# Expert stages of a two-block transformer kernel: one more unit of weights, loaded in four pieces into idle memory, the first two refills in halves, and changed counts of idle products

## The chip, the cores and the metric

The kernel runs on one core of a Trainium2 chip, and the metric is the device time of one execution in microseconds (us). The median of three runs before the change is 2097.29 us. TensorE (PE in the views) does the matrix products, VectorE (DVE) and ScalarE (ACT) the elementwise work, GpSimd (POOL) little, and SyncE (SP) issues nearly all transfers from HBM. The transfers of SP go through one queue that is spread over 16 DMA engines.

## The reference, cut to what matters

Two blocks follow one another on 256 tokens of width 1024. The first has two layers, each a mixer (attention beside a short convolution) and a mixture of experts; the second has two layers of feed-forward, mixer, feed-forward. The change is in the two expert stages and in one feed-forward's entry:

```
group = argmax(x @ w_rg + b_rg)                 # one of 4 groups
top 2 of the 8 experts of that group, gates = softmax of the two logits * p(group)
y[token] = sum over its 2 experts of
           gate * ((silu(x @ w_gate[e]) * (x @ w_up[e])) @ w_down[e])
# w_gate[e], w_up[e]: 1024 x 512, w_down[e]: 512 x 1024, 32 experts in each of 2 layers, float32
```

Each layer's experts hold 32 x 3 matrices of 2 MB (2048 KB), 201 MB a stage, and all of them are read.

## The kernel before

The program is one sequence of stages in the order of the list `STAGES`: mix0, moe0, mix1, moe1, final, ffn00, pool, ffn01, ffn10, nsa, ffn11. Every engine has its own program, written out by hand, and they meet at semaphores; nothing is reordered by a scheduler.

**Units and slots.** An expert stage (`moe0`, `moe1`) works on pairs of experts, 16 pairs. A pair needs six units of 2 MB, in the order of `PAIR`: gate of both experts, up of both, down of both. Units are numbered i = 0 to 95 through the stage, so pair p takes the units 6p to 6p + 5. They go into `SLOTS` = 10 slots of 16 KB per partition: six in the buffer `ring` and four in `work`; the last is called `SPARE`. `slot_order` says which slot unit i takes: unit i has slot i modulo 10 in that list, and so waits for the use of unit i - 10. Unit 0 takes `SPARE`.

**SP's program.** In the middle of the mixer before, `spare_load` issues unit 0. Further units follow in `moe_loads` as the mixer lets slots go: units 1 and 2, then 3 to 5, 6 and 7, 8 and 9. From unit 10 on `refill` waits, at the first unit of each two, for the signal that the two units ten places before have been read: `gate_done`, `up_done` or `down_done`. TensorE gives one `gate_done` behind all 32 gate products of a pair, one `up_done` behind the 32 up products, and two `down_done` in the down products. So units 10 and 11 wait for gate_done of pair 0, 12 and 13 for its up_done, 14 and 15 for its down_done. A wait on SP holds up everything behind it in SP's program.

**TensorE's program.** `moe` makes transposes, the router's products, and then a chain of small steps with VectorE that chooses experts. Between them stand idle products (`keep_clock`, results are not used). After the ranks comes `experts`: `gather`, and `one_pair` for each pair: `wide` for gate (bank 4), `wide` for up (bank 5), the products that add the pair before into the result (`combine`), four transposes, `gather` for the next pair, and `down`. `wide` waits for both units of its two experts before its first product.

**Idle products elsewhere.** `transpose_x` transposes x in two halves of tokens; between the halves it puts idle products, 13 in ffn01 and 7 in ffn10, nsa and ffn11.

Of the kernel before, what the change touches and what calls it, by code (L numbers as in the profile page):

```python
# [7 lines left out]
F32 = mybir.dt.float32  # L8
# [6 lines left out]
P = 128  # L15
SEQ, D = 256, 1024
TT = SEQ // P
KT = D // P
# [14 lines left out]
RING = 6  # L33
SLOTS = 10
SPARE = SLOTS - 1
HALF = 2048
# [93 lines left out]
def build(nc, a, out, stages):  # L130
    ctx = ExitStack()
    with ctx:
# [35 lines left out]
        oT_low = sb("oT_low", [P, 4, SEQ], F32R)  # L168
        gate_raw = nc.alloc_sbuf_tensor_at("gate_raw", [P, KT * 48], F32, offset=nc.sbuf_base - 4 * 4 * SEQ)
# [241 lines left out]
        y_low = nc.alloc_sbuf_tensor_at("y_low", [P, 2, 512], F32R, offset=marks_at + 4 * SEQ)  # L411

# [114 lines left out]
        def _(sp):  # L527
# [56 lines left out]
            def fill(l, i, pair):  # L584
                which, e = PAIR[i % 6]
                r = slot_order(l)[i % SLOTS]
                sp.dma_start(slot_of(r, 4 if which == "down" else KT), expert_src(l, 2 * pair + e, which)) \
                    .then_inc(M.loaded[r], 16)

            def spare_load(l):  # L590

                wait_free(SPARE)
                fill(l, 0, 0)

            def moe_loads(l):
                order = slot_order(l)
# [8 lines left out]
                for i in range(1, SLOTS):  # L605
                    if order[i] < RING:
                        wait_free(order[i])
                    elif order[i] == RING:
                        sp.wait_ge(S.out_made, w.to(S.out_made, 7))
                        w.past(S.out_made)  # L610
                    fill(l, i, i // 6)
                with sp.Fori(0, 2) as q:
                    w.enter(q, {M.gate_done: 5, M.up_done: 5, M.down_done: 10})
                    for i in range(SLOTS, 4 * SLOTS):
                        refill(i, q * 5 + i // 6)
                    w.leave(2)
                for i in range(7 * SLOTS, 6 * PAIRS):
                    refill(i, i // 6)

                left = {"gate": 1, "up": 1, "down": 2}  # L620
                for i in range(6 * PAIRS - SLOTS, 6 * PAIRS):
                    which, e = PAIR[i % 6]
                    r = order[i % SLOTS]
# [112 lines left out]
        def _(pool):  # L736
# [27 lines left out]
            for i, (st, src) in enumerate(gains):  # L764
                if stages[st] == "pool" and stages[gains[i - 1][0]] == "pool":
# [6 lines left out]
                    pool.wait_ge(S.part_loaded, 32)  # L772
# [14 lines left out]
        def _(pe):  # L787
# [31 lines left out]
            def transpose_x(name, bank):  # L819

                for t in range(TT):
# [10 lines left out]
                    if t == 0 and name in ("ffn01", "ffn10", "nsa", "ffn11"):  # L832
                        keep_clock(13 if name == "ffn01" else 7)
# [187 lines left out]
            def experts(s, f, passes, y_high, where, period):  # L1021
# [10 lines left out]
                def wide(bank, slots, halves=False):  # L1032

                    for r in slots:
                        pe.wait_ge(s.loaded[r], f.to(s.loaded[r], 16))
                    for k in range(KT):
                        if halves and k % 4 == 0:
                            pe.wait_ge(s.x_made, f.to(s.x_made))
                        for e in range(2):
                            last = pe.matmul(PS[e * CAP:(e + 1) * CAP, bank, :], xs[:, k, e * CAP:(e + 1) * CAP],  # L1040
                                             slot_of(slots[e], KT)[:, k, :], start=(k == 0), stop=(k == KT - 1))
# [55 lines left out]
                one_pair(0)  # L1097
                one_pair(1)
                each = {s.onehot: 1, s.x_made: 2, s.marks_made: 1, s.y_made: 2, s.h_made: 1, s.onehot_g: 1, s.hT_made: 1}
                per = {signal: n_ * period for signal, n_ in each.items()}  # L1100
                for p in range(period):
# [18 lines left out]
            def moe(l):  # L1120
# [14 lines left out]
                keep_clock(10)  # L1135
# [10 lines left out]
                order = slot_order(l)  # L1146
                past_more = experts(M, w, PAIRS, y_high[l], lambda p: [order[(6 * p + j) % SLOTS] for j in range(6)], 5)
# [419 lines left out]
        def _(act):  # L1567
# [188 lines left out]
            def experts(s, f, passes, y_high):  # L1756
# [18 lines left out]

                take_x()
# [130 lines left out]
            def nsa():  # L1907
# [43 lines left out]
                act.wait_ge(S.part_loaded, 48)  # L1951
# [870 lines left out]
```

## Time and profile before

| | us |
|---|---|
| median of 3 runs | 2097.29 |
| lowest, highest | 2096.09, 2098.92 |
| profiled execution, its own time | 2099.31 |
| span of its trace | 2097.5 |
| TensorE busy, share of the span | 2042.4, 97% |
| DMA, mean of the span | 286 GB/s |
| moe0, first gate product to last down product | 126.5 to 567.4 |
| moe1, the same | 686.0 to 1128.6 |

How it is read: the profiled execution took 2099.31 us, of which 2097.5 us are the span of its trace, and 1.8 us lie around it. The median of the three runs is 2.0 us below that execution. Times of a stage are counted from the span's start. TensorE's 97% include idle products and do not say that TensorE is the limit everywhere: the chain of work that ended last passes through transfers at the end of both expert stages.

### The profile page before, as it was taken

The numbers are of one execution on the slowest core, as the hardware profiler recorded it, in microseconds if no ns is written. First come the engines' busy times: TensorE is split into PE (matmuls) and PEld (weight loads), VectorE is DVE, ScalarE is ACT, GpSimd is POOL, SyncE is SP. The second block draws the span as 40 slices with busy tenths as digits, with TensorE's granted clock in tenths as the row PEclk, the third lists the DMA queues.
The fourth block names the chain that finished last, engine by engine and source line by source line (L and its number), as shares of the span: only waits on it lengthen the run. The fifth ranks groups of instructions, "written<-read, shape, count | busy, mean of one in ns | idle before, by whom it ended". The sixth has DMA issues, their size and how long they took to land.

```text
span 2097.5 us, 29206 instructions
## 1 busy us (share of the span) xinstructions
PE 2042.4 (97%) x12371; PEld 1443.2 (69%) x12371; DVE 875.0 (42%) x1244; ACT 695.5 (33%) x972; POOL 29.3 (1%) x36
## 2 busy tenths in 40 slices
PE   8999999999999999999998999999999999999998
PEld 7854444444487444444445999899989988758998
DVE  5831111111277111111115556655575567456555
ACT  4521111111253111111114333533343345454333
POOL 1100000000000000000000001000000000000000
PEclk9999999999999999999999999999999999899999
DMA  8689999999947999999999552745366334604620
GB/s 285 240 376 427 429 427 428 429 429 427 411 167 307 377 427 427 429 429 428 427 429 402 192 195 95 280 160 198 130 223 240 104 129 162 241 1 163 239 100 20
DMA packets 117642, 599.25 MB, mean 286 GB/s; under 512 B 6459, under 2 KB 22075, under 8 KB 92972
## 3 DMA queue, kind: packets, MB, share of 16 engines
q1 hardware_dynamic: 115186, 592.01, 70.2%
q0 software_dynamic: 1952, 5.78, 0.9%
q8 instruction: 74, 1.21, 0.2%
q14 instruction: 20, 0.16, 0.0%
q10 hardware_dynamic: 410, 0.09, 0.0%
HBM read 596.81 MB, written 1.05 MB: 285 GB/s over the span
## 4 chain that ended last, share of the span: by engine, by line
PE 81%; DMA 12%; DVE 6%; issue 1%; ACT 1%; ACTq 0%; SPq 0%; DVEq 0%
PE PS L1214 22%; PE PS L1040 15%; PE PS L1228 9%; PE PS L1053 9%; DMA ring<-in_w_expert_up 7%; PE PS L1027 4%; DMA work<-in_w_expert_up 4%; PE PS L886 3%; PE PS L1063 2%; PE PS L938 2%; PE PS L1352 2%; PE PS L1240 2%; PE PS L1541 1%; PE PS L1171 1%; DVE ring_r L2160 1%; DMA ring<-in_nsa_cmp_wv 1%
## 5 line engine op out<-in xcount | busy, mean ns | idle before, releaser
L1573 ACT ACTIVATE split<-ring 128x2048 fp32r<-128x2048 f32 x132 | 253.1, 1920 | 402.6 <-PE PS L1214 268.8
L1040 PE MATMUL PS<-ring,xs 128*64 128x512 f32 x1216 | 367.2, 596 | 9.2 <-DMA ring<-in_w_expert_up 5.0
L2118 DVE TENSOR_TENSOR split<-ring,split 128x2048 fp32r<-128x2048 f32 x132 | 304.2, 2304 | 167.8 <-ACT split L1573 162.7
L1214 PE MATMUL PS<-hT_high,split 128*128 128x256 f32 x2560 | 329.2, 281 | 0.5 <-DVE split L2118 0.5
L1214 PEld LDWEIGHTS PS<-hT_high,split 128*128 128x128 f32 x2560 | 316.5, 189 | 3.5 <-DVE split L2118 0.6
L1040 PE MATMUL PS<-work,xs 128*64 128x512 f32 x832 | 285.0, 601 | 7.7 <-DMA work<-in_w_expert_up 4.1
L1040 PEld LDWEIGHTS PS<-ring,xs 128*64 128x64 f32 x1216 | 118.4, 138 | 183.3 <-issue 183.3
L1228 PE MATMUL PS<-split,ffn_hid 128*128 128x512 f32 x864 | 202.6, 390 | 0.0
L2381 DVE TENSOR_TENSOR work<-PS,work 128x512 f32<-128x512 f32 x32 | 22.1, 692 | 389.5 <-PE PS L1040 389.5
L1228 PEld LDWEIGHTS PS<-split,ffn_hid 128*128 128x128 f32 x864 | 159.7, 188 | 31.7
L1214 PE MATMUL PS<-hT_low,split 128*128 128x256 f32 x1280 | 178.3, 282 | 0.0
L1040 PEld LDWEIGHTS PS<-work,xs 128*64 128x64 f32 x832 | 90.4, 139 | 127.6 <-issue 127.3
L2387 DVE SCALAR_TENSOR_TENSOR y_low<-PS,work,y_high 128x512 fp32r<-128x512 f32 x64 | 48.0, 751 | 307.1 <-ACT y_high L1774 307.1
L1053 PE MATMUL PS<-ring,work 128*64 128x512 f32 x576 | 170.0, 595 | 0.0
L1214 PEld LDWEIGHTS PS<-hT_low,split 128*128 128x128 f32 x1280 | 163.6, 189 | 0.0
L1053 PE MATMUL PS<-work 128*64 128x512 f32 x448 | 141.7, 595 | 0.1
L1573 ACT ACTIVATE work<-PS 128x512 f32<-128x512 f32 (+2 forms) x81 | 43.2, 548 | 294.6 <-PE PS L1080 277.1
L1027 PE MATMUL PS<-work,hp 128*128 128x128 f32 x1024 | 119.7, 275 | 0.5 <-DVE work L2360 0.5
L1027 PEld LDWEIGHTS PS<-work,hp 128*128 128x128 f32 x1024 | 116.8, 192 | 1.3 <-issue 1.3
L1774 ACT ACTIVATE y_high<-PS,work 128x512 fp32r<-128x512 f32 x64 | 44.0, 687 | 186.3 <-PE PS L1053 186.3
L1053 PEld LDWEIGHTS PS<-ring,work 128*64 128x64 f32 x576 | 51.7, 137 | 74.2 <-issue 72.0
L1053 PEld LDWEIGHTS PS<-work 128*64 128x64 f32 x448 | 43.4, 137 | 57.5 <-issue 56.0
(329 smaller groups left out, 2139.5 us busy)
## 6 DMA issues: line engine op xcount, KB each, us to landing
ring<-in_w_expert_gate SPq DMA_DIRECT2D x38, 2048.0 KB, 26.3
ring<-in_w_expert_up SPq DMA_DIRECT2D x38, 2048.0 KB, 25.6
ring<-in_w_expert_down SPq DMA_DIRECT2D x36, 2048.0 KB, 27.3
work<-in_w_expert_down SPq DMA_DIRECT2D x28, 2048.0 KB, 27.3
work<-in_w_expert_gate SPq DMA_DIRECT2D x26, 2048.0 KB, 29.0
work<-in_w_expert_up SPq DMA_DIRECT2D x26, 2048.0 KB, 23.3
ring<-in_ffn_w_gate SPq DMA_DIRECT2D x20, 2048.0 KB, 8.0
ring<-in_ffn_w_up SPq DMA_DIRECT2D x20, 2048.0 KB, 8.6
```

The costliest lines, as they stand in the source:

```text
L886: last = pe.matmul(PS[:, bank, (c % 2) * SEQ:(c % 2 + 1) * SEQ], wv[:, k, c * P:(c + 1) * P], hx[:, k, :], start=(n_ == 0 and k == 0), sto ...
L938: last = pe.matmul(PS[:, bank + h, :], src[:, c, t * P:(t + 1) * P], wv[:, c, h * 512:(h + 1) * 512], start=(n_ == 0 and c == 0), stop=(n_ ...
L1027: last = pe.matmul(PS[:, 6 + b, (k % 4) * P:(k % 4 + 1) * P], hp[:, t, k * P:(k + 1) * P], EB.OH[:, t, :], start=(t == 0), stop=(t == 1))
L1040: last = pe.matmul(PS[e * CAP:(e + 1) * CAP, bank, :], xs[:, k, e * CAP:(e + 1) * CAP], slot_of(slots[e], KT)[:, k, :], start=(k == 0), st ...
L1053: last = pe.matmul(PS[e * CAP:(e + 1) * CAP, 6 + c, :], EB.hT[:, k, e * CAP:(e + 1) * CAP], slot_of(slots[e], 4)[:, k, c * 512:(c + 1) * 512],
L1063: last = pe.matmul(PS[:, 2 * t + c, :], marks[:, t * P:(t + 1) * P], y[:, c, :], start=(start and y is y_high), stop=False, skip_group_che ...
L1214: last = pe.matmul(PS[:, bank, ft * SEQ:(ft + 1) * SEQ], split_cols(b, kind, part)[:, k, ft * P:(ft + 1) * P], hx[:, k, :], start=(n_ == 0 ...
L1228: last = pe.matmul(PS[:, 2 * t + c, :], ffn_hid[:, b % 2, hpart, ft, t * P:(t + 1) * P], wv[:, ft, c * 512:(c + 1) * 512], start=(b == 0 a ...
L1573: return act.activation(o, i, ACT.Copy)
L1774: act.activation(y_high[:, c, :], PS[:, 6 + c, :], ACT.Copy, scale=EB.gs[:, 0:1]).then_inc(s.y_high, 1)
L2118: v.tensor_tensor(at[:, 1], src, at[:, 0], ALU.subtract).then_inc(S.w_low, 1)
L2387: v.scalar_tensor_tensor(y_low[:, c, :], PS[:, 6 + c, :], EB.gs[:, 0:1], y_high[:, c, :], ALU.mult, ALU.subtract).then_inc(s.y_made, 1)
```

## The change

The constant `EXTRA` names an eleventh place. It is no slot: it is made of four pieces of memory of 4 KB per partition that are idle when an expert stage begins (the upper half of `hT`, the buffer `once` that lies over `oT_low`, one half of `gB`, and `y_room`, which lies over `y_low`). It takes unit 2 (`ONCE` = 2, up of the first expert of pair 0) once in each stage, and is used for nothing afterwards in it. `SPARE` moves to the end of the order of slots, and `spare_load` now issues unit 10 into it. Units 0 and 1 take the slots that were those of 1 and 2. From unit 3 on every unit has the slot that it had.

SP issues the four pieces of unit 2 behind unit 9, as soon as the router's products are done (`routed`) and both halves of the normed input are written (`h_ready`). Units 11 and 12 are then issued in halves: the first halves at a new signal of TensorE behind the first 16 of pair 0's 32 gate products, the second halves behind the last. Unit 13 alone waits for up_done of pair 0, and from unit 14 on all is as before. In pair 0 TensorE's up products wait for all four pieces. `keep_clock(10)` ahead of the ranks becomes 14, and the 13 idle products in ffn01's `transpose_x` become 7. Two counts on `part_loaded` go up by 128 for the eight pieces.

```diff
+EXTRA, ONCE = SLOTS, 2
+        once = nc.alloc_sbuf_tensor_at("once", [P, D], F32, offset=nc.sbuf_base - 4 * 4 * SEQ)
+        y_room = nc.alloc_sbuf_tensor_at("y_room", [P, D], F32, offset=marks_at + 4 * SEQ)
+        def once_parts(l):
+            return [p.rearrange("p (k n) -> p k n", k=2) for p in
+                    (hT[:, 4:8, :].rearrange("p a b -> p (a b)"), once[:, :], gB[:, l, :], y_room[:, :])]
...
-            return [SPARE, r[1], r[1] + 3] + list(range(RING, SPARE)) + [r[0], r[0] + 3, r[2], r[2] + 3]
+            return [r[1], r[1] + 3] + list(range(RING, SPARE)) + [r[0], r[0] + 3, r[2], r[2] + 3, SPARE]
+        def slot_for(l, i):
+            return EXTRA if i == ONCE else slot_order(l)[(i - (i > ONCE)) % SLOTS]
...
             def spare_load(l):
                 wait_free(SPARE)
-                fill(l, 0, 0)
+                fill(l, SLOTS, SLOTS // 6)
...
+                sp.wait_ge(S.routed, w.to(S.routed))
+                sp.wait_ge(S.h_ready, w.to(S.h_ready, 2))
+                piece = expert_src(l, ONCE % 2, PAIR[ONCE][0])
+                for j, to in enumerate(once_parts(l)):
+                    sp.dma_start(to, piece[:, 2 * j:2 * j + 2, :]).then_inc(S.part_loaded, 16)
+                for part in range(2):
+                    sp.wait_ge(M.gate_done, w.to(M.gate_done))
+                    for i in (SLOTS + 1, SLOTS + 2):
+                        fill(l, i, i // 6, part)
+                sp.wait_ge(M.up_done, w.to(M.up_done))
+                fill(l, SLOTS + 3, (SLOTS + 3) // 6)
+                first = SLOTS + 4
...
-                        keep_clock(13 if name == "ffn01" else 7)
+                        keep_clock(7)
...
                     for r in slots:
-                        pe.wait_ge(s.loaded[r], f.to(s.loaded[r], 16))
+                        if r == EXTRA:
+                            pe.wait_ge(S.part_loaded, f.to(S.part_loaded, 64))
+                        else:
+                            pe.wait_ge(s.loaded[r], f.to(s.loaded[r], 16))
...
+                        if halves and parts and k == 3:
+                            last.then_inc(s.gate_done, 1)
...
-                keep_clock(10)
+                keep_clock(14)
```

SP's program at moe0's entry before the change, from the last two of the first ten units on (`gate_done_moe` and the like are the signals of the expert stage; 128x4096 is a whole unit; an ISA row sets a register):

```order
L587 DMA ring<-in_w_expert_up 128x4096 [waits y_done] x2
L612 UNCONDITIONAL_BRANCH
L612 ISA
L587 ISA [waits gate_done_moe]
L587 DMA work<-in_w_expert_down 128x4096
L587 ISA
L587 DMA ring<-in_w_expert_down 128x4096
L587 ISA [waits up_done_moe]
L587 DMA ring<-in_w_expert_gate 128x4096
L587 ISA
L587 DMA work<-in_w_expert_gate 128x4096
L602 ISA
```

The same place of the changed kernel, up to the first wait for down_done:

```order
L603 DMA ring<-in_w_expert_up 128x4096 [waits y_done] x2
L632 DMA hT<-in_w_expert_up 128x1024 [waits h_ready,routed]
L632 DMA once<-in_w_expert_up 128x1024
L632 DMA gB<-in_w_expert_up 128x1024
L632 DMA y_room<-in_w_expert_up 128x1024
L603 DMA ring<-in_w_expert_down 128x2048 [waits gate_done_moe]
L603 DMA ring<-in_w_expert_gate 128x2048
L603 DMA ring<-in_w_expert_down 128x2048 [waits gate_done_moe]
L603 DMA ring<-in_w_expert_gate 128x2048
L603 DMA work<-in_w_expert_gate 128x4096 [waits up_done_moe]
L641 UNCONDITIONAL_BRANCH
L603 ISA [waits down_done_moe]
```

Between the last of the first units and the wait for down_done stood four whole units; now there stand the four pieces of unit 2, the halves of units 11 and 12, and unit 13.

TensorE's program at pair 0 of moe0 before the change, where the up products begin (`xs` is the gathered input; the name before it is where the weights lie):

```order
L1040 MATMUL PS<-work,xs 64x512 [waits x_made_moe]
L1040 MATMUL PS<-ring,xs 64x512
...
L1040 MATMUL PS<-ring,xs 64x512 [waits ring_loaded6_moe,ring_loaded4_moe]
L1040 MATMUL PS<-work,xs 64x512
L1040 MATMUL PS<-ring,xs 64x512
```

And of the changed kernel at the same place:

```order
L1076 MATMUL PS<-ring,xs 64x512 [waits x_made_moe]
L1076 MATMUL PS<-ring,xs 64x512 x7
L1076 MATMUL PS<-hT,xs 64x512 [waits ring_loaded6_moe,part_loaded]
L1076 MATMUL PS<-work,xs 64x512
L1076 MATMUL PS<-hT,xs 64x512
```

The up products of pair 0 waited for two early units; now they wait for `part_loaded`, the pieces that were issued last.

## Rows read from the trace of the kernel before

**Rows 1.** The page: rate of DMA in 40 slices, and the chain by engine.
```profile
GB/s 285 240 376 427 429 427 428 429 429 427 411 167 307 377 427 427 429 429 428 427 429 402 192 195 95 280 160 198 130 223 240 104 129 162 241 1 163 239 100 20
...
PE 81%; DMA 12%; DVE 6%; issue 1%; ACT 1%; ACTq 0%; SPq 0%; DVEq 0%
```

**Rows 2.** The chain that ended last: start us, us, what; moe0, then moe1.
```profile
126.52 13.91 PE PS L1040 x64
...
152.86 13.73 PE PS L1040 x64
...
179.99 13.73 PE PS L1040 x64
...
491.62 8.78 PE PS L1040 x32
...
550.36 7.09 PE PS L1040 x32
...
685.97 13.91 PE PS L1040 x64
```

**Rows 3.** Timeline of TensorE: start us, us, instruction, idle before and its releaser.
```profile
491.62 0.62 PE L1040 MATMUL PS<-work,xs 128*64 128x512 f32 x1 [2.71 <-DMA ring<-in_w_expert_up]
...
550.36 0.61 PE L1040 MATMUL PS<-ring,xs 128*64 128x512 f32 x1 [2.02 <-DMA work<-in_w_expert_up]
...
1020.82 7.50 PE L1040 MATMUL PS<-work,xs 128*64 128x512 f32 x26 [2.04 <-DMA work<-in_w_expert_up]
...
1110.02 1.08 PE L1040 MATMUL PS<-ring,xs 128*64 128x512 f32 x1 [2.25 <-DMA work<-in_w_expert_up]
```

**Rows 4.** Windows: stretch, length, busy us (x) of five engines, granted clock, DMA share, GB/s.
```profile
490.00:496.00 6.00, 4.38 (x14) 1.68 (x16) 0.00 (x0) 0.00 (x0) 0.00 (x0) 0.72 1.01 431
...
548.00:551.00 3.00, 0.97 (x6) 0.40 (x6) 0.00 (x0) 0.60 (x1) 0.00 (x0) 1.00 1.03 437
```

**Rows 5.** Timeline of SP's issues: units 8 and 9, 10, 14 and 15; moe1 last.
```profile
108.27 0.80 SPq L587 DMA_DIRECT2D ring<-in_w_expert_up  x2
...
133.74 0.35 SPq L587 DMA_DIRECT2D work<-in_w_expert_down  x1
...
152.90 0.81 SPq L587 DMA_DIRECT2D work<-in_w_expert_up  x2
...
712.35 0.81 SPq L587 DMA_DIRECT2D work<-in_w_expert_up  x2
```

**Rows 6.** By tile, moe0: issue to landing of units 8 and 9; 10; 14 and 15.
```profile
DMA to landing us min/median/max: 17.9/20.1/22.4
...
DMA to landing us min/median/max: 8.0/8.0/8.0
...
DMA to landing us min/median/max: 9.1/11.3/13.6
```

**Rows 7.** By tile, moe1: the same three, the first pair issued from 667.7 on.
```profile
DMA to landing us min/median/max: 18.7/21.2/23.6
...
DMA to landing us min/median/max: 7.9/7.9/7.9
...
DMA to landing us min/median/max: 8.9/11.1/13.3
```

**Rows 8.** Windows: a stretch of 4 KB packets alone, then one of expert weights.
```profile
609.00:612.00 3.00, 3.00 (x27) 3.00 (x26) 0.85 (x3) 2.98 (x10) 0.00 (x0) 1.00 1.03 423
...
160.00:163.00 3.00, 3.00 (x18) 1.00 (x16) 0.00 (x0) 0.37 (x1) 0.00 (x0) 1.00 1.01 431
```

**Rows 9.** Timeline around idle products: ahead of moe0's ranks, in ffn01, in ffn10.
```profile
116.68 2.14 PEld L816 LDWEIGHTS PS<-ident_r 128*128 128x128 f32 x10 [0.21 <-DVE work L2432]
...
120.17 0.30 PEld L1138 LDWEIGHTS PS<-work,cst 128*128 128x128 f32 x2 [1.35 <-DVE work L2446]
...
1343.16 1.29 DVE L2092 SCALAR_TENSOR_TENSOR x<-hp,small,x 128x1024 f32<-128x1024 f32 x1
...
1344.87 1.03 PEld L828 LDWEIGHTS PS<-cst,x 128*128 128x128 f32 x8
...
1536.16 0.86 PEld L828 LDWEIGHTS PS<-cst,x 128*128 128x128 f32 x8 [1.08 <-DVE x L2092]
```

More of the change, by code:

```diff
@@ L582, in pair_loads, with fill @@
                     sp.dma_start(dst, expert_src(l, e0 + e, which)).then_inc(s.loaded[r], 16)
-            def fill(l, i, pair):
+            def fill(l, i, pair, part=None):
                 which, e = PAIR[i % 6]
-                r = slot_order(l)[i % SLOTS]
-                sp.dma_start(slot_of(r, 4 if which == "down" else KT), expert_src(l, 2 * pair + e, which)) \
-                    .then_inc(M.loaded[r], 16)
+                r, k = slot_for(l, i), 4 if which == "down" else KT
+                to, piece = slot_of(r, k), expert_src(l, 2 * pair + e, which)
+                if part is not None:
+                    rows_ = slice(part * k // 2, (part + 1) * k // 2)
+                    to, piece = to[:, rows_, :], piece[:, rows_, :]
+                sp.dma_start(to, piece).then_inc(M.loaded[r], 16)
             def spare_load(l):
                 wait_free(SPARE)
-                fill(l, 0, 0)
+                fill(l, SLOTS, SLOTS // 6)
             def moe_loads(l):
-                order = slot_order(l)
                 def refill(i, pair):
@@ L622, in moe_loads @@
                     which, e = PAIR[i % 6]
-                    r = order[i % SLOTS]
+                    r = slot_for(l, i)
                     if r < RING or (r == SPARE and l == 0):
@@ L1019, in mixer, with experts, weights @@
                     w.past(S.loaded[MIX_RAW[l][j % 3]], 16)
-            def experts(s, f, passes, y_high, where, period):
+            def experts(s, f, passes, y_high, where, period, parts=None):
+                def weights(r, k):
+                    return parts[k // 2][:, k % 2, :] if r == EXTRA else slot_of(r, KT)[:, k, :]
                 def gather():
@@ L1097, in experts @@
                 one_pair(0)
+                if parts:
+                    for r in (where(1)[5], where(2)[0]):
+                        f.past(s.loaded[r], 16)
                 one_pair(1)
@@ L1100, in experts @@
                 per = {signal: n_ * period for signal, n_ in each.items()}
-                for p in range(period):
+                for p in range(2, 2 + period):
                     for r in where(p):
@@ L1145, in moe @@
                 pe.wait_ge(S.h_ready, w.to(S.h_ready, 2))
-                order = slot_order(l)
-                past_more = experts(M, w, PAIRS, y_high[l], lambda p: [order[(6 * p + j) % SLOTS] for j in range(6)], 5)
+                past_more = experts(M, w, PAIRS, y_high[l], lambda p: [slot_for(l, 6 * p + j) for j in range(6)], 5,
+                                    once_parts(l))
                 pe.wait_ge(S.flag_ready, w.to(S.flag_ready))
@@ L1774, in one_pair @@
                         act.activation(y_high[:, c, :], PS[:, 6 + c, :], ACT.Copy, scale=EB.gs[:, 0:1]).then_inc(s.y_high, 1)
+                if s is M:
+                    f.past(s.gate_done)
                 take_x()
```

26 lines of the change are left out of this document (14 added, 12 removed).

## The prediction

> **What bounds the kernel now.** I read the page first. The DMA line stands at 427 to 429 GB/s from the third to the tenth slice and again through moe1, and the chain gives DMA 12% of the span [rows 1]. The chain in order of time comes next. In the middle of moe0 pairs follow one another at 152.86 and 179.99, 27.1 us apart, with nothing but TensorE in the chain; at the end the up products start at 491.62 and 550.36, 58.7 us for two pairs, 29.4 each [rows 2]. That is the price of a pair's six units: units 8 and 9, issued at 108.27 and 0.4 us later, land after 17.9 and 22.4 us, so 126.2 and 131.1, 4.9 us apart [rows 5, 6]; six are 29.4. TensorE lives on the stock of units at first, DMA falls back by 2.3 us a pair, and at the end the stage waits for DMA: 2.71 and 2.02 us in moe0, 2.04 and 2.25 in moe1 [rows 3]. So the end of an expert stage is the moment at which DMA is through, and it moves by exactly what DMA gains or loses at the entry.
>
> At the entry DMA does stand still. Unit 9 lands at 131.1, and unit 10 is issued only at 133.74, behind gate_done of pair 0 [rows 5, 6]. It lands 8.0 us after its issue, 3.1 more than a unit takes in a full queue: a start out of rest costs that. In moe1 unit 9 was issued at 668.1 and lands at 691.7, and unit 10 needs 7.9 [rows 7]. This gap is what the change is about.
>
> **The eleventh unit: the count.** What matters for the end is how many units have been issued before each wait. Before: 10 at the entry, 2 at gate_done and 2 at up_done, so 14 ahead of down_done of pair 0, which lets 14 and 15 go. After: 11 at the entry, 2 in halves, 1 at up_done: again 14. The eleventh place isn't used again, so unit 13 alone follows up_done. From unit 14 on both kernels issue at the same signals. The question is only when unit 14 lands. Before, DMA is still at work when down_done comes: 14 is issued at 152.90 and lands after 9.1 us, at 162.0; from rest it would take 8.0 [rows 5, 6]. In moe1 it is 712.35 + 8.9 = 721.25, and from rest 7.9 [rows 5, 7]. After, the 14 units are through early (131.1 + 4 x 4.9 = 150.7), DMA rests until down_done, and unit 14 lands 8.0 after its issue. The gap isn't closed, it is moved behind up_done. So the gain is at most 9.1 - 8.0 = 1.1 us in moe0 and 8.9 - 7.9 = 1.0 in moe1, and only if TensorE's down_done isn't later. The halves bring units 11 and 12 forward, but they end in the same rest, and are worth nothing.
>
> **A new wait on TensorE.** Unit 2 was among the first to land. Now it is the last of eleven and is needed second. The queue is full from 109 on, so the early issue of the pieces (about 115) doesn't help: unit 2 lands one unit behind unit 9. Its packets are 4 KB instead of 16. A stretch of 4 KB packets moved 423 GB/s at a share of 1.03, one of expert weights 431 at 1.01 [rows 8]: 423/1.03 = 411 against 427, 4% or 0.2 us a unit. That makes 131.1 + 5.1 = 136.2 in moe0, and 691.7 + 5.1 = 696.8 in moe1. TensorE is ready for up half way through its 64 products of 13.91 us: 126.52 + 6.95 = 133.5 and 685.97 + 6.95 = 692.9 [rows 2]. The stall is **2.7 us in moe0 and 3.9 us in moe1**. Behind it are queued the up products, the transposes, the gather and the down products of pair 0, and so up_done and down_done; SP's refills and the whole queue wait for those. ScalarE's work on the gate lies in the stall, but up's own path is as long as before.
>
> **What the stall does to the clock.** At the stages' ends stalls of 2.71, 2.04 and 2.25 us were each followed by a stretch at half clock (of its two levels, 2.4 and 1.2 GHz, the lower: 0.72 on average in 490 to 496), one of 2.02 us was not [rows 3, 4]. The 32 products behind the first took 8.78 us, those behind the last of moe0 7.09 [rows 2]: 1.7 us. Two stalls longer than nearly all of these should mostly pay this: 1.7 each. Bounds: 0 and 1.7.
>
> **Sum.** moe0: 2.7 + 1.7 - 1.1 = +3.3. moe1: 3.9 + 1.7 - 1.0 = +4.6. TensorE's own pairs shift by more (4.4 and 5.6) than DMA, but the waits at the end take that up. From unit 16 on the signals come while DMA has work, as before.
>
> **Idle products.** Ahead of the ranks ten weight loads take 2.14 us from 116.68, so end at 118.82, and the next instruction waits 1.35 us for VectorE until 120.17 [rows 9]. Four more are 0.86 us and end at 119.7, 0.5 ahead: cost 0. Without that cover they would cost 0.86 a stage. They hold up a clock that the windows of that stretch have at full speed, so gain 0. In ffn01 x is ready at 1343.16 + 1.29 = 1344.45, and the transposes start at 1344.87; in ffn10, with 7, they wait 1.08 us and start as x comes [rows 9]. So 7 in ffn01 gain 0.3 to 0.4; the bound above is a clock that falls, +1.7, but ffn10 has that very wait and no fall. I take -0.3.
>
> The sum is +3.3 + 4.6 - 0.3 = **+7.6 us**. It is a difference, so it is added to the median of 2097.29 (the profiled execution, 2099.31, had one fall of the clock on its path at moe1's end, and lies 2.0 higher): **2104.9 us**.
>
> **A rule of the skill.** The stretch of 4 KB packets loses 4% [rows 8]. The Trainium skill (DMA: Bandwidth & Descriptors, Bandwidth) says to batch transfers to 1 MiB or more for at least 75% of peak, and its table has 1 MB at 78%. By this the pieces of 512 KB would be a bad size. By it, at 78%, unit 2 would take 4.9 / 0.78 = 6.3 us, an estimate from that page and the 4.9 of the trace. The trace speaks against it where transfers stand in a full queue, since the fixed part of one is hidden by the next; it would matter if the engines had to come to rest between pieces.
>
> **Rivals.**
> *The clock holds.* The stalls are as computed, but one of them or both leave the clock alone, as 2.02 us did [rows 3]. Then the sum is 5.9 or 4.2: 2103.2 or 2101.5.
> *Unit 2 is in time.* If the pieces overtake, or the tail of the queue is uneven and shorter than its last landing says, the stall is under 1.1 us. Without any stall: -1.1 - 1.0 - 0.3 = -2.4, 2094.9. For it: landing is the slowest of 16 engines. Against: the last landings are evenly 4.9 to 5.4 apart. This is the side that isn't slower; it decides at a stall of 1.1 us.
> *The gap is closed for good.* Without the rest, unit 10 would land at 131.1 + 4.9 = 136.0 instead of 133.74 + 8.0 = 141.7, and at 696.6 instead of 701.1 in moe1: 5.7 and 4.5. If all that reached the end the time would be 2097.3 - 10.2 - 0.3 = 2086.8. It needs down_done before DMA is through with 14 units, at 150.7; before it came at 152.90. The count speaks against it.
> *Small pieces cost more.* The engines could come to rest between pieces. A rest costs 3.1 us [rows 6]; if the four pieces of unit 2 pay half of one between them, each stage is 1.5 later: 2107.9 (with a whole one in each, 2111.1). Against: rows 8. By the table of the Trainium skill named above it would be 6.3 - 5.1 = 1.2 us a stage, an estimate.
>
> **How the numbers follow.** Forecast with the clock falling at both stalls 0.45; clock holding once or twice 0.29; unit 2 in time 0.11; gap closed 0.08; small pieces 0.07. What this kernel's measurement can tell from no change is about 0.2%, 4.2 us: below 2093.1 is faster, above 2101.5 slower. Slower: 0.45 + 0.07 + three quarters of 0.29 = 0.74. Faster: 0.08 and a little, 0.09. Same: 0.17. The range leaves out the two better rivals (0.19): low 2099.5, since at the ends of the stages the clock can also fall once more or less (1.7), and high 2108.5.
>
> **What the profile will show.** DMA busy without a break from 109 to about 150, then a rest of 5 us or more until pair 0's down_done. The first up product of pair 0 waits 2 to 3 us for `part_loaded` in moe0 and 3 to 4.5 in moe1, and half clock behind it. Unit 14 about 8 us from issue to landing. The first gate product unmoved at 126.5, the last down product of moe0 near 570.7. In ffn01 a wait of 1 us ahead of the second transposes. It is wrong if TensorE doesn't wait at pair 0, or if unit 14 is issued before DMA is through; then the time is 2095 or less.

## The result and the profile after

The changed kernel takes 2106.69 us (median of 14 runs, 2101.34 to 2109.76). The kernel before, run beside it on the same chip, takes 2099.64 us (14 runs, 2096.09 to 2102.19); its first three runs, on which the prediction stood, had a median of 2097.29. The ratio is 1.0031, 95% interval 1.0023 to 1.0040: slower by 7.0 us, where 7.6 were forecast. The profiled execution has a span of 2102.3 us and a time of its own of 2104.21.

The page of the changed kernel, rate of DMA in 40 slices and the chain by engine, beside [rows 1]:

```profile
GB/s 290 236 354 415 428 427 428 427 428 428 415 164 305 352 428 427 428 428 428 427 428 407 225 200 64 282 184 200 107 243 235 94 135 170 241 1 161 240 100 20
...
PE 79%; DMA 14%; DVE 5%; ACT 1%; issue 0%; SPq 0%; ACTq 0%; DVEq 0%
```

DMA holds 14% of the chain instead of 12%, and the third and fourth slices (105 to 210 us, the entry of moe0) moved less than before: 354 and 415 GB/s against 376 and 427. The change was to take a rest out of DMA, and the rate at the entry fell.

The chain in order of time (start us, us, what), pairs 0 and 1 of moe0, the end of moe0, the same of moe1; beside [rows 2]:

```profile
115.53 21.08 DMA y_room<-in_w_expert_up
136.66 8.44 PE PS L1076 x32
...
157.53 13.73 PE PS L1076 x64
...
564.75 7.10 PE PS L1091 x32
...
680.16 20.55 DMA y_room<-in_w_expert_up
700.76 7.11 PE PS L1076 x32
...
720.30 13.73 PE PS L1076 x64
...
1128.45 7.10 PE PS L1091 x32
```

The last piece of unit 2, `y_room`, is now on the chain in both stages, ahead of pair 0's up products. Pair 1 starts at 157.53 instead of 152.86, so 4.7 us later.

TensorE's timeline of the changed kernel (start us, us, instruction, idle before and its releaser): pair 0's first up product in each stage, a product behind it at full clock, then waits at the stages' ends, beside [rows 3]:

```profile
136.66 1.11 PE L1076 MATMUL PS<-hT,xs 128*64 128x512 f32 x1 [3.91 <-DMA y_room<-in_w_expert_up]
...
139.76 0.59 PE L1076 MATMUL PS<-once,xs 128*64 128x512 f32 x1
...
436.58 7.09 PE L1076 MATMUL PS<-ring,xs 128*64 128x512 f32 x32 [0.97 <-DMA ring<-in_w_expert_up]
...
465.95 8.78 PE L1076 MATMUL PS<-work,xs 128*64 128x512 f32 x32 [2.05 <-DMA work<-in_w_expert_up]
...
700.76 0.64 PE L1076 MATMUL PS<-hT,xs 128*64 128x512 f32 x1 [2.14 <-DMA y_room<-in_w_expert_up]
...
999.54 7.09 PE L1076 MATMUL PS<-ring,xs 128*64 128x512 f32 x32 [1.18 <-DMA ring<-in_w_expert_up]
```

The stall is there in both stages, 3.91 and 2.14 us. Behind the first a product takes 1.11 us instead of 0.59: the lower of the two levels. Behind the second it doesn't. The same waits of the kernel before show what reached the stages' ends:

```profile
432.15 7.09 PE L1040 MATMUL PS<-ring,xs 128*64 128x512 f32 x32 [1.20 <-DMA ring<-in_w_expert_up]
...
991.46 7.09 PE L1040 MATMUL PS<-ring,xs 128*64 128x512 f32 x32 [1.10 <-DMA ring<-in_w_expert_up]
```

436.58 against 432.15 is +4.4 us, 999.54 against 991.46 is +8.1. Both are moments at which a unit lands and TensorE had been waiting, so DMA was 4.4 us late in moe0 and 3.7 more in moe1. At the very end of moe1 the kernel before had a half clock on its path (up products of 8.71 us at 1110.02) and the changed one had not, which leaves +6.9 for the last down products (1128.45 against 1121.51), and +7.0 at the next stage's first long group of products (1155.62 against 1148.61). At the end of the span only +4.8 of it is left (2102.3 against 2097.5): 0.6 is gained by 1365.55 (before 1359.11), most of it in ffn01, and 1.7 in nsa, where a group of 72 products of TensorE took 14.06 us before (at 1786.18) and 12.45 now. The granted clock there was 0.76 on average before (1786 to 1800) and is 0.87 now (1792 to 1805). The group takes 14.06 in both profiles of the kernel before, 12.45 and 12.46 in those of the changed kernel, and 14.07 in `e1_pieces_first`; why isn't shown. So the profiled executions are 4.9 us apart and the medians 7.0, and the +7.0 at 1155 is no confirmation of the 7.0 of the medians.

SP's issues of the changed kernel, beside [rows 5]: units 8 and 9, the last piece of unit 2, unit 13, units 14 and 15, and 14 and 15 of moe1:

```profile
107.48 0.80 SPq L603 DMA_DIRECT2D ring<-in_w_expert_up  x2
...
115.53 0.43 SPq L632 DMA_DIRECT2D y_room<-in_w_expert_up  x1
...
145.12 0.33 SPq L603 DMA_DIRECT2D work<-in_w_expert_gate  x1
157.75 0.89 SPq L603 DMA_DIRECT2D work<-in_w_expert_up  x2
...
720.57 1.24 SPq L603 DMA_DIRECT2D work<-in_w_expert_up  x2
```

Issue to landing, one line of code in a stretch: units 8 and 9, 13, 14 and 15, 16 and 17 of moe0, then 8 and 9, 14 and 15 of moe1, beside [rows 6, 7]:

```profile
DMA to landing us min/median/max: 19.1/21.4/23.7
...
DMA to landing us min/median/max: 8.7/8.7/8.7
...
DMA to landing us min/median/max: 7.9/10.1/12.3
...
DMA to landing us min/median/max: 11.0/13.7/16.3
...
DMA to landing us min/median/max: 18.6/20.9/23.2
...
DMA to landing us min/median/max: 8.1/10.1/12.1
```

Units 16 and 17 of moe0 in the kernel before:

```profile
DMA to landing us min/median/max: 12.0/14.3/16.5
```

Windows of the changed kernel (busy us of five engines, granted clock, DMA share, GB/s):

```profile
132.00:136.00 4.00, 0.75 (x4) 0.00 (x0) 0.00 (x0) 0.60 (x1) 0.00 (x0) 1.00 1.03 421
...
144.00:148.00 4.00, 3.10 (x23) 2.17 (x20) 1.45 (x3) 0.60 (x1) 0.00 (x0) 1.00 0.62 168
...
152.00:156.00 4.00, 4.00 (x20) 1.29 (x18) 0.75 (x1) 0.69 (x1) 0.00 (x0) 1.00 0.02 4
156.00:160.00 4.00, 4.00 (x22) 1.35 (x20) 1.47 (x5) 1.97 (x2) 0.00 (x0) 1.00 0.38 78
```

The kernel before rested between units 9 and 10. From its trace, a stretch of that rest and one in which the changed kernel now rests:

```profile
132.00:136.00 4.00, 4.00 (x22) 1.35 (x20) 0.00 (x0) 0.60 (x1) 0.00 (x0) 1.00 0.39 90
...
152.00:156.00 4.00, 4.00 (x20) 1.29 (x18) 1.65 (x5) 1.97 (x2) 0.00 (x0) 1.00 0.97 414
```

So the old rest is gone, and two new ones are there: from 152 to about 158, behind unit 13, which was foreseen, and a short one in 144 to 148 ahead of unit 13, which was not. While TensorE waits for the last piece, in 132 to 136, DMA is at full rate (421 GB/s): the stall is not a rest of DMA.

### The profile page after: what moved, and what is told of

Its sections match the earlier page's. It is cut to its first block, busy times and chain, and to the rows that moved or that the text cites. A ratio compares the mean times of both kernels' runs of the same rounds, so it can differ in the third digit from the quotient of the medians.

```text
span 2102.3 us, 29264 instructions
## 1 busy us (share of the span) xinstructions
PE 2045.8 (97%) x12373; PEld 1443.4 (69%) x12373; DVE 874.7 (42%) x1244; ACT 695.4 (33%) x972; POOL 29.0 (1%) x36
## 4 chain that ended last, share of the span: by engine, by line
PE 79%; DMA 14%; DVE 5%; ACT 1%; issue 0%; SPq 0%; ACTq 0%; DVEq 0%
PE PS L1255 22%; PE PS L1076 15%; PE PS L1269 9%; PE PS L1091 9%; DMA ring<-in_w_expert_up 7%; PE PS L1060 4%; DMA work<-in_w_expert_up 4%; PE PS L915 3%; PE PS L1101 2%; PE PS L967 2%; DMA y_room<-in_w_expert_up 2%; PE PS L1393 2%; PE PS L1281 2%; PE PS L1582 1%; PE PS L1212 1%; DVE ring_r L2203 1%
## 5 line engine op out<-in xcount | busy, mean ns | idle before, releaser
L1076 PE MATMUL PS<-ring,xs 128*64 128x512 f32 x1216 | 353.1, 598 | 9.2 <-DMA ring<-in_w_expert_up 7.6
L1076 PE MATMUL PS<-work,xs 128*64 128x512 f32 x800 | 271.1, 604 | 4.9 <-DMA work<-in_w_expert_up 4.1
L1076 PEld LDWEIGHTS PS<-ring,xs 128*64 128x64 f32 x1216 | 113.5, 138 | 183.9 <-issue 183.6
## 6 DMA issues: line engine op xcount, KB each, us to landing
ring<-in_w_expert_up SPq DMA_DIRECT2D x36, 2048.0 KB, 26.6
work<-in_w_expert_up SPq DMA_DIRECT2D x26, 2048.0 KB, 23.2
```

## Experiments

Each is the kernel before or the changed one with one edit. Ratios are against the kernel before, run beside them, with 95% intervals.

### The two originals once more

Two runs set the scale for all others: the kernel before under another name (`c1_before_again`) and the changed kernel once more (`c2_after_again`).

> The kernel before itself, as if it were an experiment. Two edits that by their profiles should move nothing or 0.6 us (idle products alone 0.999, late gather alone 0.9988) came out 2 us faster. Expected by the theory that this is scatter between programs and chips: ratio 1.000 with an interval that covers 0.999. If it comes out at 0.999 the comparison itself leans by so much, and all ratios shift by it; if it is 1.000 with a narrow interval, the two small gains are real and have a cause that was not foreseen.

> The changed kernel itself again, for a second profile: its stalls at pair 0 were 3.9 and 2.1 us, with the clock falling behind the first alone. Expected: ratio 1.003; waits for the pieces of 2 to 4 us in both stages; the clock falls behind those that lie so in most cases; DMA loses 3 to 5 us more a stage than before between the first expert unit's issue and the end of pair 1.

Measured: 2098.21 us, 0.9988 [0.9978, 0.9998], and 2107.72 us, 1.0033 [1.0023, 1.0044]. An identical program came out 0.12% lower than its twin. The comparison leans by about that much (the control was measured in one set of runs and is used for all, so this is itself good to 0.1% only), so a ratio of 0.999 here is no gain, and the changed kernel is slower by 0.43 to 0.45% when it is set against this control. In `c2_after_again` the stalls, from TensorE's timeline, are

```profile
135.80 0.64 PE L1076 MATMUL PS<-hT,xs 128*64 128x512 f32 x1 [2.03 <-DMA y_room<-in_w_expert_up]
...
698.91 0.64 PE L1076 MATMUL PS<-hT,xs 128*64 128x512 f32 x1 [2.33 <-DMA y_room<-in_w_expert_up]
```

and neither is followed by half clock (0.64, not 1.11). This execution's own time was 2102.34 us, the lowest of its nine runs, and the profiled execution of the first 14 (2104.21) was the fourth from below. So the two profiles of the changed kernel show its faster executions.

### The pieces ahead of units 8 and 9, or between them

```diff
 # e1_pieces_first: the changed kernel with
-                for i in range(SLOTS):
+                for i in range(8):
                     if i != ONCE:
...
                 for j, to in enumerate(once_parts(l)):
                     sp.dma_start(to, piece[:, 2 * j:2 * j + 2, :]).then_inc(S.part_loaded, 16)
+                entry(8)
+                entry(9)
```

> The changed kernel, with the four pieces of unit 2 issued ahead of units 8 and 9 instead of behind them. They should land near 126 in moe0, 7 us before TensorE needs them; units 8 and 9 land near 131 and 136 and are needed near 159. Theory (a new wait, and a gap that is only moved): TensorE does not wait at pair 0, DMA still rests between about 150 and down_done of pair 0, unit 14 lands 8 us after its issue. The end moves by -1.1, -1.0 and -0.3 against the kernel before: 2.4 us faster than before, ratio 0.9989, some 9 us faster than the changed kernel. Rival (the gap is closed for good and the wait of TensorE had eaten it): 10 us faster than before, ratio 0.995. Rival (small pieces or halves slow DMA): no faster than before, with units taking over 5.1 us each in the entry.

Measured: 2096.69 us, 0.9984 [0.9975, 0.9993], 10.0 us less than the changed kernel. Its chain and two of its windows:

```profile
125.69 13.91 PE PS L1082 x64
...
152.03 13.73 PE PS L1082 x64
...
549.37 8.78 PE PS L1082 x32
...
560.94 7.04 PE PS L1097 x32
...
1120.51 7.10 PE PS L1097 x32
```

```profile
148.00:152.00 4.00, 4.00 (x22) 1.43 (x20) 0.75 (x1) 0.69 (x1) 0.00 (x0) 1.00 0.17 74
152.00:156.00 4.00, 4.00 (x22) 1.29 (x19) 1.65 (x5) 1.97 (x2) 0.00 (x0) 1.00 0.70 221
```

TensorE's 64 products of pair 0 run through in 13.91 us as in the kernel before: the stall is gone, and with it all of the slowdown. The last down products start at 560.94 and 1120.51, against 564.75 and 1128.45 in the changed kernel. In moe0 that is no earlier than in the kernel before (560.33), but there the clock stands between: the last up products, which start when their unit lands, start at 549.37 against 550.36 [rows 2], 1.0 us earlier, and then take 8.78 us at half clock against 7.09. And 0.8 of that 1.0 is TensorE's earlier first gate product (125.69 against 126.52). In moe1 the last up products start at 1110.62 against 1110.02, and the kernel before has the half clock behind them. Counted from the first gate product of the stage to the start of the last up products it is 423.7 us here and 423.8 before in moe0, 424.1 and 424.1 in moe1. No gain of the eleventh unit is seen in this profile. The windows say why: DMA rests in 148 to 154, behind unit 13, exactly where the count puts it. The rest was moved, and hardly shortened.

`e9_pieces_ahead_of_9` is the same with the pieces between units 8 and 9 (`range(9)`, and `entry(9)` alone behind them).

> The changed kernel with the four pieces of unit 2 issued between units 8 and 9: one place earlier in the queue than in the change, two places later than in the run with the pieces first. They then land one unit earlier, near 131.6 in moe0, and TensorE is ready for up near 132.7 to 133.5. Theory (the stall is the difference of these two times and nothing else): no wait of more than a few tenths at pair 0, no fall of the clock behind it, the time of the run with the pieces first, ratio 0.9984. Rival (a wait for pieces costs by being split over four transfers or by coming late in the queue, in any place): between the two, near 1.000.

Measured: 2097.28 us, 0.9986 [0.9977, 0.9995], and no wait at pair 0. One place further ahead in the queue, 4.9 us, is enough. The pieces are the same four transfers into the same places, so the stall is not the price of splitting the unit: it comes from the place of unit 2 behind unit 9.

### How much of it is the clock

```diff
 # e4_idle_in_stall: the changed kernel with
+                    if p == 0 and parts:
+                        keep_clock(10, 5)
                     wide(5, slots[2:4]).then_inc(s.up_done, 1)
```

> The changed kernel with 10 idle products (about 2.1 us) of TensorE ahead of pair 0's up products, so that the wait for the last piece is filled in part. Theory (the stall costs 2.1 to 3.9 us by itself and about 1.4 to 1.7 more where the clock falls behind it): the wait for the pieces is no shorter in all, but no stretch at half clock follows it, and the time is 1.5 to 3 us below that of the changed kernel, ratio to before near 1.002. Rival (the clock has no part in it): the same time as the changed kernel, ratio 1.003. If the idle products are longer than the stall in one stage, it is later there by the difference.

Measured: 2102.74 us, 1.0014 [1.0006, 1.0023], 4.0 us less than the changed kernel, or 3.6 by the ratios (0.0017). TensorE's timeline:

```profile
135.56 0.64 PE L1076 MATMUL PS<-hT,xs 128*64 128x512 f32 x1 [0.46 <-DMA y_room<-in_w_expert_up]
...
700.27 0.64 PE L1076 MATMUL PS<-hT,xs 128*64 128x512 f32 x1 [1.16 <-DMA y_room<-in_w_expert_up]
```

Ten idle products stand where TensorE would have waited, and no half clock follows. The pieces land when they land: the up products start at 135.56 and 700.27 here, at 136.66 and 700.76 in one profile of the changed kernel, at 135.80 and 698.91 in the other. The edit doesn't bring the unit earlier, so the clock is the likeliest reason for the 3.6 to 4.0 us, 1.8 to 2.0 a stage, and the 1.7 of the forecast would fit. It is argued and not shown. The two profiles of the changed kernel have one fall behind four stalls, and it cost 1.3 us, while a gain of 1.8 a stage asks for a fall at nearly every stall. These two profiles are of faster executions, so they don't rule that out. The profile of this run shows no gain: its last down products of moe1 start at 1129.22, later than in both (1128.45, 1126.41), since the up products ahead of them fell to half clock. And the size is loose: the intervals 1.0006 to 1.0023 and 1.0023 to 1.0040 touch.

### The parts alone

`e2_halves_alone` is the kernel before with units 10 and 11 in halves, `e3_idle_alone` the kernel before with the new numbers of idle products, `e8_pieces_first_whole` is `e1_pieces_first` without the halves.

```diff
 # e3_idle_alone: the kernel before with
-                        keep_clock(13 if name == "ffn01" else 7)
+                        keep_clock(7)
...
-                keep_clock(10)
+                keep_clock(14)
```

```diff
 # e2_halves_alone: the kernel before with
+                for part in range(2):
+                    sp.wait_ge(M.gate_done, w.to(M.gate_done))
+                    for i in (SLOTS, SLOTS + 1):
+                        fill(l, i, i // 6, part)
```

```diff
 # e8_pieces_first_whole: e1_pieces_first with
-                for part in range(2):
-                    sp.wait_ge(M.gate_done, w.to(M.gate_done))
-                    for i in (SLOTS + 1, SLOTS + 2):
-                        fill(l, i, i // 6, part)
+                sp.wait_ge(M.gate_done, w.to(M.gate_done))
+                for i in (SLOTS + 1, SLOTS + 2):
+                    fill(l, i, i // 6)
```

> The kernel before, with only units 10 and 11 issued in halves (first halves behind the first 16 gate products of pair 0). Ten slots, unit 2 early, no new wait. Theory (what counts is that DMA is through with 14 units just before down_done): DMA starts 3.5 us earlier, is through near 153.5, and unit 14 lands at most 1.1 us earlier in moe0 and 1.0 in moe1: 2.1 us faster than before, ratio 0.999, as much as the eleventh unit and the halves together without the stall. Rival (earlier refills bring all of their 3.5 us a stage to the end): 7 us faster, ratio 0.9967.

> The kernel before with only the counts of idle products changed: 14 instead of 10 ahead of the ranks in both expert stages, 7 instead of 13 in ffn01. Theory: the four more are covered by VectorE's chain, cost 0; ffn01 gains 0.3 us. Ratio 0.9999, no difference that can be measured. Rival (they hold up the ranks): 0.9 us a stage, +1.8 us; the profile would show the first gate product later against the router's last product.

> The kernel with the pieces ahead of units 8 and 9, but units 11 and 12 whole behind gate_done of pair 0, as the refills were before. Theory: DMA has work until 136, gate_done comes at 132.6, so the queue doesn't run dry there, and the rest ahead of down_done is the same: same time as with halves, ratio 0.9984, unit 14 issued at the same distance from the first gate product. Rival (the halves bring a part of the gain): slower by 1 us or more a stage, 0.9995.

Measured: 2097.00 us, 0.9986 [0.9977, 0.9994]; 2098.64 us, 0.9990 [0.9982, 0.9999]; 2098.08 us, 0.9986 [0.9975, 0.9997]. All three lie within 0.0002 of the control at 0.9988. The idle products are worth nothing that can be measured. The halves alone move half of the rest, as two windows of `e2_halves_alone` show:

```profile
128.00:132.00 4.00, 4.00 (x20) 1.29 (x18) 0.00 (x0) 0.06 (x1) 0.00 (x0) 1.00 0.47 127
...
152.00:156.00 4.00, 4.00 (x22) 1.29 (x19) 1.65 (x5) 1.97 (x2) 0.00 (x0) 1.00 0.67 193
```

There are now two rests where there was one, and the time is the same. With the eleventh unit in place the halves add nothing either: 0.9984 with them, 0.9986 without, and unit 14 is issued 26.6 us behind the first gate product in both (125.69 and 152.25; 129.10 and 155.66).

### An earlier down_done

If the rest sits between up_done and down_done, an earlier down_done should shorten it. In pair 0 the gather for pair 1 (32 products, 3.57 us) stands ahead of the down products; these runs put it behind them. Then ScalarE copies its result later, and pair 1 starts no earlier. The same edit lets pair 1's gate products begin on the first half of the gathered input, as pair 0's do (not in the cut below).

```diff
 # e5_both_gather_late: e1_pieces_first, and e6_gather_late: the kernel before, with
-                    if not last_pair:
+                    late = s is M and p == 0
+                    if not last_pair and not late:
                         pe.wait_ge(s.onehot, f.to(s.onehot))
                         gather()
                     pe.wait_ge(s.hT_made, f.to(s.hT_made))
-                    return down(slots[4:6], last_pair)
+                    hint = down(slots[4:6], last_pair, late)
+                    if late:
+                        pe.wait_ge(s.onehot, f.to(s.onehot))
+                        gather(0)
+                    return hint
```

> The kernel with the pieces ahead of units 8 and 9, and in pair 0 of both expert stages the gather for pair 1 (32 products, 3.6 us) behind the down products instead of ahead of them, in two banks of PSUM that are idle there. Down products then start as soon as ScalarE has copied the turned h, and down_done of pair 0 comes 2.5 to 3 us earlier, at about 149.4 in moe0, when DMA is just getting through with 14 units (150). Theory (the gap had only been moved behind up_done; the end goes with the landing of the units behind it): the rest of DMA ahead of unit 14 nearly disappears, with the 3.1 us that a start out of rest costs; a new short rest may come ahead of unit 16, which waits for gate_done of pair 1. 2.5 to 5 us a stage less than with the pieces first alone, so 2087 to 2092, ratio 0.994 to 0.9965. Rival (pair 0's down_done does not matter, the change of place in the queue was all): same as pieces first alone, ratio 0.9984.

> The kernel before with only the late gather in pair 0. down_done of pair 0 comes 2.5 to 3 us earlier, as in the run beside it. Theory: DMA is still at work on units 10 to 13 until about 156.7, so unit 14 lands when it did (about 162 in moe0), and nothing moves at the stages' ends: ratio 1.000, within 1 us of before. Rival (TensorE's own path through pair 0 is what counts, or an earlier down_done is worth its time anywhere): 5 to 6 us faster, ratio 0.9973.

> The kernel with ten slots and units 10 and 11 in halves, with the late gather in pair 0: no eleventh unit. DMA is through with 14 units near 153, down_done comes near 149.7: no rest there. Theory: unit 14 lands near 157.5 instead of 160.5, 3 us earlier a stage, no rest ahead of unit 16: about 6 us less than halves alone, 2091, ratio 0.996. If the eleventh unit were worth anything beyond the halves, the run with both would be faster than this one by its part; by the theory the difference is the rest that is left ahead of unit 16, 0 to 2 us a stage in either direction.

`e7_halves_gather_late` is `e2_halves_alone` with this edit. Measured: 2096.11 us, 0.9976 [0.9966, 0.9986]; 2099.85 us, 0.9988 [0.9979, 0.9997]; 2097.39 us, 0.9983 [0.9974, 0.9992]. The one without a new rest is equal to the control, as expected. The other two were expected at 0.994 to 0.9965 and at 0.996, and missed by size. The windows of `e5_both_gather_late`:

```profile
148.00:152.00 4.00, 4.00 (x28) 2.44 (x25) 1.36 (x4) 0.69 (x1) 0.00 (x0) 1.00 0.50 143
...
160.00:164.00 4.00, 4.00 (x20) 1.29 (x18) 0.00 (x0) 0.60 (x1) 0.00 (x0) 1.00 0.90 328
```

and its issues and landings of units 14 and 15, then its issue of 16 and 17:

```profile
150.29 0.89 SPq L603 DMA_DIRECT2D work<-in_w_expert_up  x2
160.89 0.81 SPq L603 DMA_DIRECT2D ring<-in_w_expert_down  x2
```

```profile
DMA to landing us min/median/max: 8.0/10.1/12.3
```

Unit 14 is issued 23.5 us behind the first gate product (126.76) instead of 26.6 in `e1_pieces_first` (125.69, 152.25). That came just after DMA had run dry, so it still took 8.0 us, not 4.9: a rest that is shortened but not closed still pays for the start. And units 16 and 17, which wait for pair 1's gate products, were issued at 160.89, 34.1 us behind the first gate product against 33.2, since the gather now stands ahead of pair 1. In 160 to 164 DMA loses a little again (328 GB/s), and it is paid again: unit 15 landed at 163.1 and unit 16 lands only at 170.7, 7.6 behind it instead of 4.9. Of unit 14's lead of 3.7 us (158.3 against 162.0) unit 16 has 1.1 left (170.7 against 171.8). The rest goes from one signal of TensorE to the next. What is left beyond the control is 0.12%, with intervals that overlap ([0.9966, 0.9986] and [0.9978, 0.9998]): this is the best version found, and whether it beats the kernel before stays open.

## Why the prediction was right, and where it was off

**The count.** Right. 14 units stand ahead of pair 0's down_done before and after, and the rest reappeared behind unit 13: 4 GB/s in 152 to 156, unit 14 from rest in 7.9 us, where 8.0 was said. The rival in which the gap is closed for good would have shown 10 us of gain in `e1_pieces_first`, which has the eleventh unit without the stall; it shows 0.0004 beyond the control, 0.8 us. One reading of the page was off: the DMA line is full from the fourth slice on; the third has 376, which is the gap at moe0's entry [rows 1].

**What a start from rest costs.** This term was mis-sized. The prediction credited 1.1 and 1.0 us because unit 14 lands sooner behind its issue (9.1 - 8.0, 8.9 - 7.9), and so it does, but three units on most of that is gone. Unit 17 lands 16.5 us behind its own issue at 160.2 before and 16.3 behind 164.9 after, so at 176.7 and 181.2: 23.8 and 23.4 us behind the issue of unit 14, 0.4 gained. In moe1 it is 23.7 and 23.8, nothing gained. `e1_pieces_first` has 23.2 in moe0 and 23.7 in moe1, `c2_after_again` 23.3 and 24.0. A full queue lands four units in 4 x 4.9 = 19.6, so a start from rest costs 3.5 to 4.4 by the fourth unit, and not the 3.1 that its first unit shows. The trace of the kernel before had it: unit 10 was issued from rest at 133.74, and unit 13, the fourth, landed at 157.1, 23.4 later (in moe1 23.1). How the landing of the later units is slowed isn't shown.

**The stall.** Right in kind and cause, wrong in each stage. 2.7 and 3.9 us were forecast, with 2 to 3 and 3 to 4.5 as what the profile would show; 3.91 and 2.14 were found, both outside, and 2.03 and 2.33 in the second profile of the same program. The sum, 6.6, is near the first profile's 6.05 by luck; the second has 4.36. The step that gave the moment of landing held: unit 9 landed at 107.9 + 23.7 = 131.6 and the last piece at 115.53 + 21.08 = 136.6, 5.0 behind it, where 5.1 was worked out from [rows 8]; in moe1 672.5 + 23.2 = 695.7 and 700.7, again 5.0. The table of the Trainium skill (DMA: Bandwidth & Descriptors, Bandwidth), by which the estimate was 6.3, isn't borne out for pieces that stand in a full queue; its heading says that it was measured on transfers issued from GpSimd, these are issued from SP, and 78% is its row for 1 MB, not for 512 KB. What moved the stall was the other end, the moment at which TensorE is ready. The prediction took it from one profile, and the first gate product of moe0 lies between 125.5 and 129.1 in the profiles of all runs. In moe1 the entry had half clock ahead of the ranks. From the windows and timelines of the changed kernel:

```profile
678.00:681.00 3.00, 3.00 (x14) 2.52 (x14) 2.65 (x13) 0.21 (x1) 0.00 (x0) 0.61 1.00 426
```

```profile
678.64 6.88 PE L845 MATMUL PS<-ident_r 128*128 128x512 f32 x22
685.36 0.30 PE L1179 MATMUL PS<-work,cst 128*128 128x32 f32 x2
```

```profile
683.74 0.22 DVE L2489 TENSOR_TENSOR work<-work 128x64 f32<-128x64 f32 x1
```

VectorE's last step ahead of the ranks ended at 683.96, and the ranks started only at 685.14 to 685.36, behind 22 idle products in one row that took 6.88 us. Before, TensorE had waited 1.37 us for that step. So TensorE came to pair 0 later, and waited less for the pieces. Here **the step by which the four more idle products cost 0 failed**: the cover of 0.5 us was read at full speed, and with half clock in it the row of 22 took 6.88 us, against 5.34 in moe0 of the same profile; it covers the wait and holds the ranks 1.2 us, which is what four of 22 take of 6.88. The second profile has the same in moe1 (6.86). It cost nothing in the end only because the stall behind it took it up.

**The clock.** The price of a fall was near (8.44 us for 32 products against 7.11, 1.3 here; 1.7 at the stages' ends), and its frequency was read too simply. "Both fall" was the likeliest case. One of four stalls in two profiles fell, the 3.91; those of 2.14, 2.03 and 2.33 didn't. But stalls of 2.04 and 2.25 were followed by a fall in [rows 3], and one of 2.05 in this profile (8.78 us at 465.95). The trace of the kernel before has a counterexample that the prediction doesn't name: a wait of 2.04 us at 461.52 with 32 products in 7.09 behind it, beside the one of 2.04 at 1020.82 with a fall. The length of a wait alone doesn't tell it here. `e4_idle_in_stall` puts 1.8 to 2.0 a stage on the average of many runs if all of its gain is the clock, which is argued above and not shown.

**The sum.** From the rows of the profiled execution, in us (+ is later):

| term | forecast moe0, moe1 | found moe0, moe1 |
|---|---|---|
| TensorE ready for pair 0's up, without what moe0 handed on | 0, 0 | -0.8, +1.3 |
| the stall | +2.7, +3.9 | +3.9, +2.1 |
| slower up products | +1.7, +1.7 | +1.5, +0.2 |
| landing of the units behind down_done | -1.1, -1.0 | -0.4, +0.1 |
| DMA late at the stage's end | +3.3, +4.6 | +4.4, +3.7 |

The first gate product is 0.8 earlier in moe0 (125.73 against 126.52), and in moe1 TensorE was ready at 698.62 against 692.92, 5.7 later, of which 4.4 came from moe0. The up products took 8.44 and 7.11 against half of 13.91. The first three found terms come to 4.6 and 3.6; unit 14's issue is 157.75 - 152.90 = 4.85 later in moe0, and less the 0.4 of unit 17 that is the 4.4 at the end. The terms are rounded, and 0.2 of moe0 is SP's issue, which follows TensorE a little later than before. The two stages together are 7.9 in the forecast and 8.1 in the profile, and this is luck: slower up products in both stages where only one had a fall (3.4 against 1.7) and 0.6 too much stall were made up by a credit for the start that didn't come (2.1 against 0.3) and by an entry 0.5 later in sum. A second thing was missed: up_done came so late in moe0 (unit 13 issued at 145.12) that DMA rested ahead of unit 13 too. It didn't matter, since only the moment of unit 14 counts. The last down product of moe0 was forecast near 570.7 and ended at 571.9.

**ffn01.** Forecast -0.3. The wait appeared as said, with its 1.02 us:

```profile
1351.49 0.85 PEld L857 LDWEIGHTS PS<-cst,x 128*128 128x128 f32 x8 [1.02 <-DVE x L2135]
```

The two groups of loads are 3.45 us apart (the first starts at 1348.04), 3.83 before (1341.04, 1344.87); the products behind them 3.24 against 3.85. So 0.4 to 0.6, slightly more than forecast, with no fall of the clock behind it.

**The time.** The difference of the medians, +7.0 us, is 0.6 from the forecast; against the control, whose program is the kernel before, it would be 9.0 to 9.4 (0.43 to 0.45%), 1.4 to 1.8 above it. The median, 2106.69, is 1.8 above 2104.9 and within 2099.5 to 2108.5: the reference point is 2.4 higher (three runs of the kernel before gave 2097.29, fourteen 2099.64), the difference 0.6 lower. The reason given for the reference, that the profiled execution had one fall of the clock on its path, missed the slow group at 1786.18.

## What to carry to other kernels

When buffers are added to close a gap in DMA, count what has been issued ahead of each signal of the consumer: if the count ahead of the last of them is the same, the gap moves behind it and nothing is gained. A unit that is added at the end of a queue must be the one that is needed last; here the order alone was worth 10 us, against some 0.8 us for the extra buffer itself, which can't be told from nothing. And take the price of a start from rest a few transfers on, not from the first one. And run the kernel before as one of the experiments, before gains of 0.1% are explained.

## What the runs showed of the hardware that was not expected

- A transfer of 2 MB that finds DMA at rest takes 7.7 to 8.1 us, and 8.0 also where the rest was short (143 GB/s in the four microseconds around it in `e5_both_gather_late`), while units in a full queue land 4.9 apart. As far as these runs go, the price is for the start, not for the length of the rest. By the fourth unit it has grown from 3.1 to between 3.5 and 4.4 us.
- Four pieces of 512 KB in a full queue landed 5.0 us behind the unit ahead, twice, against 4.9 for a unit in one transfer.
- Stalls of TensorE of nearly the same length stand with and without half clock behind them: 2.04 with and 2.04 without in one profile of the kernel before, 2.05 with and 2.14 without in one of the changed kernel, and 2.33 without in the other.
- The kernel with ten idle products in each of the two stalls was 3.6 to 4.0 us shorter, though they compute nothing and the stall is one on DMA. Its cause is argued, not shown.
- A row of 22 idle products took 5.34 us at full speed and 6.88 with half clock in it, so idle products that are hidden at full speed can hold up what stands behind them.
